# A two-layer encoder kernel: attention units interleaved with half chunks of the value projection, late roots on GpSimd, at most three parts behind a down step

## The chip, the core and the metric

The kernel runs on one core of a Trainium2 chip. The metric is device time of one execution in microseconds. The engines are TensorE (PE, its weight loads PEld), VectorE (DVE), ScalarE (ACT), GpSimd (POOL) and SyncE (SP), which issues the weight transfers. All data is float32.

## What is computed

The input x has 256 positions of 1024 channels. Layer 0 mixes with a recurrent (RG-LRU) and an mLSTM group; layer 1 mixes with differential attention. Each mixer is followed by a mixture of 32 experts, of which each position uses two. What matters here is the attention and what lies around it:

```python
hn = rms_norm(h, norm_mix_g[layer])
q, k, v = jnp.split(hn @ w_qkv, [DIFF_WIDTH, 2 * DIFF_WIDTH], axis=-1)
q = q.reshape(B, S, H, 2, DIFF_QK_DIM)            # 8 heads, 2 components of 64
scores = jnp.einsum('bqhcd,bkhcd->bhcqk', q_blk, k) * scale
scores = scores - slopes * dist                    # distance of the positions
probs = jax.nn.softmax(jnp.where(allowed, scores, -jnp.inf), axis=-1)
diff = probs[:, :, 0] - lam * probs[:, :, 1]
out = jnp.einsum('bhqk,bkhe->bqhe', diff, v)       # v has 128 columns a head
out = rms_norm(out, norm_g) * (1.0 - lambda_init)
h = h + out.reshape(B, S, DIFF_WIDTH) @ w_o
h = h + hierarchical_moe(rms_norm(h, norm_ffn_g[layer]), ...)
```

## The kernel before

All weights stream once from memory in steps of 2 MB (2,097,152 bytes), 104 a layer: 8 for the mixer (in layer 1 six for Q, K and V, `CHUNKS`, and two for the output projection), and for each of 8 batches of 4 experts 8 up steps and 4 down steps. They land in a ring of 9 places (`ring`), three steps a layer in other buffers. SyncE issues them in the order of `load_order`. A place is loaded again once the count `steps_done` says that the step in it (`USER`) has been used; since SyncE waits in order, one late step holds all behind it.

In layer 0 the down steps of the last seven batches (`DEFER`) are deferred and come by output quarter q: `("down", q, j)`, with the addition of their result to the sum one place later (`scatter`). When a quarter of the residual is complete (`rows`), it is transposed (`turn`) and the Q, K and V chunks already multiply the two blocks of 128 rows that it makes (`part`, g the quarter, c the chunk, i its half): the norm's root is left for later. VectorE adds each part in SBUF (L1923 copies the first, L1926 adds). `late_order` writes this order down, with a budget `room` that says how many parts follow a down step; TensorE, VectorE and ScalarE all run through it. Its end is the last quarter: the norm's mean on VectorE (L1519), the root on GpSimd (`inverse_root`, L697), the root spread over all partitions (`spread`, L1551, from L745 on TensorE), then the last parts, with roots multiplied into Q and K on VectorE (`root`, L1930), and the input scaled into `xT` by the root in two halves (`scale`, L1561).

Attention runs by the list `ATTEND`, which all engines follow. For head n: **S** scores on TensorE (L1161), VectorE adds the distances and takes the maxima (L2005, L2011, L2013), ScalarE the exponentials (L1462); **T**: VectorE makes the difference of the two softmaxes (L2020 to L2029), TensorE transposes it (L1170), ScalarE copies that (L1486); **V**: TensorE multiplies by the values (L1179). **P** is one of `PIECES`: P0 to P3 the last quarter of the second halves of Q and K (L1151, VectorE adds and roots, L1991, L1994), P4 and P5 each half of the second value chunk at once, 8 matmuls of 512 columns over all rows from `xT` (`project_N`, L819), copied by ScalarE. **QA** is the squares of head group 0 on ScalarE (L1472), **MA** their mean on VectorE, **TA** the scaling (L2042) and transposition (L1197) of the group, **DA** its copy (L2051), **O0** to **O3** the first half of the output projection, in two (L1205, L903). Behind the list come the squares of group 1, which wait until all eight V are done, the mean, the root on GpSimd, the scaling and `turn_heads(1)` (L1197), then the second half of the projection (L1205, L903), norm and routing. SyncE's step behind the mixer's places waits for these counts; the first step that goes on in the regular way (124) waits for the first up step of layer 1 (L979).

PSUM banks 0 to 3 are given in turn to the names in `FILLS`; `HELD` names keep theirs until `end`. The distance table `dist` of attention is made on GpSimd (L709 to L719), after the fourth root: its scratch space `sp_` lies where layer 0's late buffers lie.

Of the kernel before, what the change touches and what calls it, by code (L numbers as in the profile page):

```python
# [9 lines left out]
ALU = mybir.AluOpType  # L10
# [3 lines left out]
P = 128  # L14
# [115 lines left out]
def late_order(layer):  # L130

    last = DEFER[layer]
    waiting, room, n = [], 0.0, 0
    for q in range(NQ):
        for j in range(last):
            yield ("down", q, j)
            if n > 0:
                yield ("scatter", n - 1)
            n += 1
            if q > 0 and j == 0:  # L140
                yield ("rows", q - 1)
# [48 lines left out]
ATTEND = ("S0 S1 P4 T0 S2 V0 P0 T1 S3 V1 P5 T2 V2 P2 T3 V3 QA S4 S5 P1 P3 MA T4 S6 V4 TA T5 DA S7 V5 O0 T6 O1 V6 "  # L190
          "T7 O2 V7 O3").split()
# [3 lines left out]
def attend_fills():  # L195
    for x in ATTEND:
        if x == "TA":
            yield from ("dy0", "dy1")
        elif x in ("O2", "O3"):
            yield f"mix1.{x[1]}"  # L200
        elif x[0] == "S":
            yield from (f"ds{x[1]}.0", f"ds{x[1]}.1")
        elif x[0] == "T":
            yield f"dt{x[1]}"
        elif x[0] == "P":
            yield PIECES[int(x[1])]

# [10 lines left out]
HELD = ("mix1.2", "mix1.3")  # L218
# [27 lines left out]
def build(nc, x, x_turned, param_cols, gate_bias, block_weights, route_weights, route_bias, lambda_vectors, gate_weights,  # L246
          mixer_slots, moe_slots, final_norm_g, out):
    with ExitStack() as ctx:
# [3 lines left out]
        def sem(name):  # L252
            return ctx.enter_context(nc.semaphore(name))
# [95 lines left out]
        late_sgt = [view(6400 + max(max(DEFER) - 4, 1) * FF + n * TT * P, TT, P) for n in range(max(DEFER))]  # L349
# [112 lines left out]
        q_rooted = sem("q_rooted")  # L462
        xs_filled = sem("xs_filled")
# [202 lines left out]
        def _(pool):  # L666
            steps = [0]

# [33 lines left out]
            inverse_root(rstd)  # L702

            pool.wait_ge(h_ready, TT * NH + TT * NQ)
# [24 lines left out]
        def _(pe):  # L729
# [409 lines left out]
            def piece(i):  # L1139
                name = PIECES[i]  # L1140
                if i >= 4:
                    if i == 4:
                        pe.wait_ge(xT_ready, 2)
                    project_N(s1 + 3, [name], first=i % 2)
                    return
                w = slot_k(s1 + 4 + i // 2)
                wait_free(pe, name)
                for a in range(2):
                    for k in (KT - 2, KT - 1):
                        n = (2 * (i % 2) + a) * P  # L1150
                        ins = pe.matmul(bank_of(name)[:, a * S:(a + 1) * S], w[:, k, n:n + P], raw[:, k, :],  # L1151
                                        start=(k == KT - 2), stop=(k == KT - 1))
                full(ins, name)

# [55 lines left out]
            for x in ATTEND:  # L1210
# [3 lines left out]
                elif x[0] == "P":  # L1214
                    piece(i)
                elif x[0] == "S":
                    if i in (DH // 2, DH // 2 + 2):
                        pe.wait_ge(q_rooted, 6 if i == DH // 2 else 8)
# [30 lines left out]
        def _(act):  # L1249
# [116 lines left out]
            def packed(layer, batch):  # L1366
# [3 lines left out]
                act.wait_ge(hT_full, b + 1)  # L1370
                act.activation(hT_of(layer, batch).rearrange("p f c -> p (f c)"), turn_ps[:, :], ACT.Copy)\
# [123 lines left out]
        def _(dve):  # L1495
# [396 lines left out]
            def late_downs(layer):  # L1892
# [5 lines left out]
                for x in late_order(layer):  # L1898
# [17 lines left out]
                    elif x[0] == "spread":  # L1916
                        spread(1)
# [14 lines left out]
                    elif x[0] == "scale":  # L1932
                        late_wait_read(dve, ("turn", NQ - 1))
                        scaled(1, x[1])
# [50 lines left out]
            def last_part(i):  # L1985
# [149 lines left out]
```

## Time and profile before

| | |
|---|---|
| median of 3 runs | 1186.36 us (1184.75 to 1186.79) |
| profiled execution | 1183.61 us, its span 1181.9 us |
| TensorE matmul busy | 871.4 us (74%), granted clock 0.911 |
| VectorE, ScalarE, GpSimd busy | 226.6, 124.5, 15.1 us |
| weight transfers | 441.63 MB, mean 374 GB/s over the span |
| chain that ended last | "issue" 39%, PE 34%, DMA 23%, DVE 3% |

The profile is of one execution; its own time lies 2.75 us under the median. A timeline row merges neighbouring instructions of one kind on an engine: start, length, count, and in brackets the idle time of the engine before it with what ended it. A matmul's length includes the drain of the array, so the next may start before it ends. Granted clock 1.0 is TensorE's 2.4 GHz, 0.5 its 1.2 GHz.

### The profile page before, as it was taken

How to read it: one execution, taken by the hardware profiler on the slowest of the kernel's cores; microseconds unless marked ns; L12 is line 12 of the kernel's file. 1: busy time of each engine (PE TensorE's matmuls, PEld its weight loads, DVE VectorE, ACT ScalarE, POOL GpSimd, SP SyncE). 2: the span in 40 equal slices, each digit the busy share in tenths (PEclk: the TensorE clock that was granted, in tenths of full speed). 3: DMA queues.
4: the chain of work that ended last, by engine and by line, in shares of the span. 5: the costliest groups of instructions: out<-in, count | busy, mean ns of one | idle time of the engine just before them, and what ended most of it. 6: DMA issues, size and time to landing. Idle time of an engine off the chain costs nothing.

```text
span 1181.9 us, 13953 instructions
## 1 busy us (share of the span) xinstructions
PE 871.4 (74%) x6212; PEld 455.2 (39%) x6212; DVE 226.6 (19%) x494; ACT 124.5 (11%) x322; POOL 15.1 (1%) x34
## 2 busy tenths in 40 slices
PE   7999996956565656497999778997666666576654
PEld 5867453312121213264666454543132313132312
DVE  3744221111011100011216452211000101000001
ACT  1312110000000001101112232000000000000002
POOL 1000000000000000000001000000000000000000
PEclk9999998988898889798999888999898979888888
DMA  9953689999999999999996136899999999999995
GB/s 366 426 231 127 238 350 426 428 427 428 428 428 427 428 429 428 425 429 426 359 424 271 72 143 232 348 429 426 428 429 427 427 428 428 427 428 429 425 427 247
DMA packets 32991, 441.63 MB, mean 374 GB/s; under 512 B 5024, under 2 KB 5152, under 8 KB 6176
## 3 DMA queue, kind: packets, MB, share of 16 engines
q1 hardware_dynamic: 32624, 440.13, 88.9%
q8 instruction: 52, 0.85, 0.3%
q10 hardware_dynamic: 304, 0.56, 0.1%
q14 instruction: 11, 0.09, 0.0%
HBM read 439.63 MB, written 1.05 MB: 373 GB/s over the span
## 4 chain that ended last, share of the span: by engine, by line
issue 39%; PE 34%; DMA 23%; DVE 3%; ACT 0%; POOL 0%; SPq 0%; POOLq 0%; DVEq 0%; ACTq 0%
DMA ring<-in_moe_slots 23%; PE bank L808 5%; PE bank L979 5%; PE bank L950 4%; PE bank L1031 3%; PE bank L903 3%; PE bank L819 2%; PE bank L964 2%; PE bank L1205 1%; PE bank L936 1%; PE bank L760 1%; PE bank L1025 1%; PE bank L1161 1%; PE bank L1179 1%; DMA ring<-in_mixer_slots 1%
## 5 line engine op out<-in xcount | busy, mean ns | idle before, releaser
L979 PE MATMUL bank<-ring,arena 128*32 128x512 f32 x2016 | 286.6, 704 | 174.7 <-DMA ring<-in_moe_slots 163.2
L979 PEld LDWEIGHTS bank<-ring,arena 128*32 128x32 f32 x2016 | 62.0, 120 | 360.1 <-DMA ring<-in_moe_slots 214.4
L950 PE MATMUL bank<-ring,arena 128*32 128x256 f32 x1280 | 83.7, 409 | 22.1 <-DMA ring<-in_moe_slots 17.9
L1855 DVE TENSOR_TENSOR arena<-bank,cols 128x512 f32<-128x512 f32 x32 | 22.1, 692 | 336.4 <-PE bank L936 336.3
L936 PEld LDWEIGHTS bank<-arena,xs 128*128 128x128 f32 x512 | 61.6, 197 | 31.6 <-issue 31.3
L950 PE MATMUL bank<-ring,hx 128*32 128x256 f32 x640 | 47.9, 450 | 34.6 <-DMA ring<-in_moe_slots 33.3
L964 PE MATMUL bank<-arena 128*128 128x256 f32 x256 | 70.5, 403 | 0.0
L936 PE MATMUL bank<-arena,xs 128*128 128x128 f32 x512 | 67.3, 286 | 1.8 <-DVE arena L1868 1.2
L950 PEld LDWEIGHTS bank<-ring,arena 128*32 128x32 f32 x1280 | 40.8, 116 | 60.3 <-DMA ring<-in_moe_slots 24.1
L1369 ACT ACTIVATE arena<-bank 128x512 f32<-128x512 f32 x16 | 9.6, 597 | 513.8 <-PE bank L979 513.8
L808 PE MATMUL bank<-hx,ring 128*128 128x256 f32 x256 | 56.6, 380 | 0.0
L964 PEld LDWEIGHTS bank<-arena 128*128 128x128 f32 x256 | 44.8, 192 | 28.0 <-issue 24.1
L1868 DVE COPY arena<-bank 128x256 f32<-128x256 f32 x16 | 6.8, 425 | 237.1 <-PE bank L989 237.1
L1031 PE MATMUL bank<-xs,ring 128*128 128x256 f32 x224 | 50.9, 379 | 0.9 <-DVE xs L1538 0.9
L808 PEld LDWEIGHTS bank<-hx,ring 128*128 128x128 f32 x256 | 48.3, 190 | 6.8 <-issue 0.4
L1364 ACT ACTIVATE arena<-bank 128x256 f32<-128x256 f32 x64 | 24.6, 384 | 247.1 <-PE bank L950 247.1
L1031 PEld LDWEIGHTS bank<-xs,ring 128*128 128x128 f32 x224 | 42.4, 190 | 7.3 <-DVE xs L1538 1.2
L950 PEld LDWEIGHTS bank<-ring,hx 128*32 128x32 f32 x640 | 21.4, 126 | 57.7 <-DMA ring<-in_moe_slots 38.4
L903 PE MATMUL bank<-ring,xs 128*128 128x512 f32 x96 | 42.5, 594 | 1.3 <-DVE xs L1737 1.3
L1005 PE MATMUL bank<-ident,arena 128*128 128x128 f32 x64 | 10.2, 283 | 35.3 <-DVE arena L1878 35.3
L1926 DVE TENSOR_TENSOR arena<-bank,arena 128x512 f32<-128x512 f32 x26 | 17.9, 690 | 62.1 <-PE bank L1031 50.9
L819 PE MATMUL bank<-ring,hx 128*128 128x512 f32 x64 | 28.2, 596 | 0.0
(254 smaller groups left out, 597.5 us busy)
## 6 DMA issues: line engine op xcount, KB each, us to landing
ring<-in_moe_slots SPq DMA_DIRECT2D x186, 2048.0 KB, 40.6
ring<-in_mixer_slots SPq DMA_DIRECT2D x15, 2048.0 KB, 20.1
arena<-in_moe_slots SPq DMA_DIRECT2D x4, 2048.0 KB, 9.8
hx<-in_moe_slots SPq DMA_DIRECT2D x2, 2048.0 KB, 8.3
ring<-in_mixer_slots SPq DMA_DIRECT2D x2, 1024.0 KB, 8.3
xs<-in_x_turned SPq DMA_DIRECT2D x2, 512.0 KB, 4.1
hx<-in_x SPq DMA_DIRECT2D x2, 512.0 KB, 7.7
out<-xs SPq DMA_DIRECT2D x2, 512.0 KB, 3.1
```

What stands on the lines that cost most here:

```text
L760: ins = pe.matmul(bank_of(name)[:, c * S:(c + 1) * S], w[:, i, k, c * P:(c + 1) * P], raw[:, k, :], start=(k == 0), stop=(k == KT - 1))
L808: ins = pe.matmul(bank_of(name)[:, c * S:(c + 1) * S], w[:, k, n:n + P], xT[:, k, :], start=(k == 0), stop=(k == KT - 1))
L819: ins = pe.matmul(bank_of(name)[:, :], lhs[:, k, t * P:(t + 1) * P], w[:, k, :], start=(k == 0), stop=(k == KT - 1))
L903: ins = pe.matmul(bank_of(f"mix{layer}.{turn}")[:, :], yT[:, k, t * P:(t + 1) * P], slot_k(layer * LAYER_STEPS + 6 + n)[:, k, :], start=(k ...
L936: ins = pe.matmul(gather_ps[part][:, k * P:(k + 1) * P], xs[:, t, kt * P:(kt + 1) * P], sel[:, t, :, :].rearrange("p e c -> p (e c)"), sta ...
L950: ins = pe.matmul(y[e * CAP:(e + 1) * CAP, 0:QUARTER], turned[:, f, e * CAP:(e + 1) * CAP], w[:, e, f, :], start=(f == 0), stop=(f == FT - ...
L964: pe.matmul(acc_of(t, q), sgt_of(layer, b)[:, t, :], y_s[:, no % 2, :], start=False, stop=False, skip_group_check=True).then_inc(scattered, 1)
L979: ins = pe.matmul(hy[half][e * CAP:(e + 1) * CAP, :], xg[buf][:, n, e * CAP:(e + 1) * CAP], slot_e(step)[:, e, half * HALF:(half + 1) * HALF],
L1031: ins = pe.matmul(bank[:, a * S:(a + 1) * S], w[:, k, n:n + P], raw[:, k, :], start=(k == ks[0]), stop=(k == ks[1]))
L1364: act.activation(y_s[:, no % 2, :], hy[no % 2][:, 0:QUARTER], ACT.Copy).then_inc(y_copied, 1)
L1855: dve.tensor_tensor(xg[buf][:, part * GH:(part + 1) * GH, :], gather_ps[part][:, :].rearrange("p (k c) -> p k c", k=GH), cols[:, at:at + G ...
L1926: late_freed(dve.tensor_tensor(v, late_bank(x)[:, :], v, ALU.add), x)
```

## The change

- `late_order`: at most three parts behind one down step. The end of the late order has no more `scale` steps and one root behind each part.
- GpSimd scales `xT` (two instructions of 128x1024) once VectorE has copied the spread root, and multiplies the root into the four partial sums of the second Q and K chunks (128x512) ahead of their last quarter; `P0` to `P3` then multiply `xT` instead of `raw`, and VectorE only adds.
- The value chunk's halves P4 and P5 become A0 A1 and B0 B1, four matmuls of 512 columns each; `ATTEND` is `S0 S1 P0 P2`, then half a chunk between a V and the next T, S5 ahead of QA, and at the end `V6 O2 T7 O3 V7` for `V6 T7 O2 V7 O3`.
- The distance table is made at the start of the late batches of layer 0 instead of behind the fourth root; two buffers move for it and ScalarE waits for it in the late batch 4.

```diff
-            while room >= 1 and waiting:
-                room -= 1
-                yield waiting.pop(0)
+            for _ in range(3):
+                if room >= 1 and waiting:
+                    room -= 1
+                    yield waiting.pop(0)
...
-        todo = [rooted[0], rooted[1], ("scale", 0), rooted[2], ("scale", 1), rooted[3]] + rooted[4:]
         for n, x in enumerate(end[2:]):
-            yield from todo[2 * n:2 * n + 2]
+            yield rooted[n]
             yield x
-        yield from todo[2 * len(end[2:]):]
+        yield from rooted[len(end[2:]):]
...
-ATTEND = ("S0 S1 P4 T0 S2 V0 P0 T1 S3 V1 P5 T2 V2 P2 T3 V3 QA S4 S5 P1 P3 MA T4 S6 V4 TA T5 DA S7 V5 O0 T6 O1 V6 "
-          "T7 O2 V7 O3").split()
+ATTEND = ("S0 S1 P0 P2 A0 T0 S2 V0 A1 T1 S3 V1 B0 T2 S4 V2 B1 T3 S5 V3 QA P1 P3 MA T4 S6 V4 TA T5 DA S7 V5 O0 T6 O1 "
+          "V6 O2 T7 O3 V7").split()
-HELD = ("mix1.2", "mix1.3")
+HELD = ("mix1.2", "mix1.3", "dv2", "dv3")
...
-            inverse_root(rstd)
-            pool.wait_ge(h_ready, TT * NH + TT * NQ)
+            pool.wait_ge(steps_done, up_step(0, first, 0) + 1)
...
+            inverse_root(rstd)
+            pool.wait_ge(spread_copied, 1)
+            for half in range(2):
+                pool.tensor_tensor(xT[:, half * GH:(half + 1) * GH, :], raw[:, half * GH:(half + 1) * GH, :],
+                                   spread_roots[1].unsqueeze(1).broadcast_to([P, GH, S]), ALU.mult)\
+                    .then_inc(xT_scaled, 1)
...
+            for c, i in ((4, 0), (5, 0), (4, 1), (5, 1)):
+                v = part_of_chunk(c, i).rearrange("p (a s) -> p a s", a=2)
+                pool.tensor_tensor(v, v, spread_roots[1].unsqueeze(1).broadcast_to([P, 2, S]), ALU.mult)\
+                    .then_inc(partly_rooted, 1)
...
+            def half_chunk(i, part):
+                name = PIECES[4 + i]
+                if part == 0:
+                    wait_slot(pe, s1 + 3)
+                    wait_free(pe, name)
+                for k in range(part * GH, (part + 1) * GH):
+                    ins = pe.matmul(bank_of(name)[:, :], xT[:, k, i * P:(i + 1) * P], slot_k(s1 + 3)[:, k, :],
+                                    start=(k == 0), stop=(k == KT - 1))
+                if part == 1:
+                    full(ins, name)
...
-                late_wait_read(dve, ("part", NQ - 2, c, i % 2))
+                dve.wait_ge(partly_rooted, {0: 1, 2: 2, 1: 3, 3: 4}[i])
                 wait_full(dve, name)
                 free(dve.tensor_tensor(v, bank_of(name)[:, :], v, ALU.add), name)
-                wait_read(dve, name)
-                v = v.rearrange("p (a s) -> p a s", a=2)
-                dve.tensor_tensor(v, v, spread_roots[1].unsqueeze(1).broadcast_to([P, 2, S]), ALU.mult)\
-                    .then_inc(q_rooted, 1)
```

How the order moves. The operand names are those of buffers (`ring` the weights, `xs` the unscaled turned input, `hx` the residual or xT, `arena` the rest). Lines of the changed kernel lie some 18 to 35 further on.

TensorE, third quarter of the late downs (a down step is x16 of 256 columns with its scatter x2 behind it; L1031, L1025 before and L1049, L1043 after are parts, x4 a Q or K part, x2 a value part). Before:

```order
L1052 MATMUL bank<-ident,hx 128x128 x4
L950 MATMUL bank<-ring,hx 32x256 x16
L964 MATMUL bank<-arena 128x256 x2
L1031 MATMUL bank<-xs,ring 128x256 x16
L1025 MATMUL bank<-ring,xs 128x512 x4
L950 MATMUL bank<-ring,hx 32x256 x16
L964 MATMUL bank<-arena 128x256 x2
L950 MATMUL bank<-ring,arena 32x256 x16
```

The changed kernel:

```order
L1070 MATMUL bank<-ident,hx 128x128 x4
L968 MATMUL bank<-ring,hx 32x256 x16
L982 MATMUL bank<-arena 128x256 x2
L1049 MATMUL bank<-xs,ring 128x256 x12
L968 MATMUL bank<-ring,hx 32x256 x16
L982 MATMUL bank<-arena 128x256 x2
L1049 MATMUL bank<-xs,ring 128x256 x4
L1043 MATMUL bank<-ring,xs 128x512 x4
```

Six parts in a row have become three, the next down step, and the other three.

VectorE behind the last quarter (L1926 and L1960 add a part, L1551 and L1950 copy the spread root, L1930 and L1964 are roots, L1561 scales xT). Before:

```order
L1551 COPY lam_rows<-bank 128x256
L1926 TENSOR_TENSOR arena<-bank,arena 128x512
L1930 TENSOR_TENSOR arena<-arena,lam_rows 128x512 x2
L1926 TENSOR_TENSOR arena<-bank,arena 128x512
L1561 TENSOR_TENSOR hx<-xs,lam_rows 128x1024
L1930 TENSOR_TENSOR arena<-arena,lam_rows 128x512
L1926 TENSOR_TENSOR arena<-bank,arena 128x512
L1561 TENSOR_TENSOR hx<-xs,lam_rows 128x1024
L1930 TENSOR_TENSOR arena<-arena,lam_rows 128x512
L1926 TENSOR_TENSOR arena<-bank,arena 128x512 x2
```

The changed kernel:

```order
L1950 COPY lam_rows<-bank 128x256
L1960 TENSOR_TENSOR arena<-bank,arena 128x512
L1964 TENSOR_TENSOR arena<-arena,lam_rows 128x512
L1960 TENSOR_TENSOR arena<-bank,arena 128x512
L1964 TENSOR_TENSOR arena<-arena,lam_rows 128x512
L1960 TENSOR_TENSOR arena<-bank,arena 128x512
L1964 TENSOR_TENSOR arena<-arena,lam_rows 128x512
L1960 TENSOR_TENSOR arena<-bank,arena 128x512
L1964 TENSOR_TENSOR arena<-arena,lam_rows 128x512
L1960 TENSOR_TENSOR arena<-bank,arena 128x512
```

The two 128x1024 scalings are gone, and each root stands between two additions. They stand on GpSimd now, behind its root L704, with the four partial roots:

```order
L724 MEMSET arena 64x64 x2
L704 TENSOR_TENSOR small<-small 128x2
L730 TENSOR_TENSOR hx<-xs,lam_rows 128x1024 x2
L738 TENSOR_TENSOR arena<-arena,lam_rows 128x512 x4
L704 TENSOR_TENSOR small<-small 128x8 x2
```

TensorE from T1 (L1170, L1194: transposition; L1161, L1185: scores; L1179, L1203: values; L1151: last quarter of Q or K; L819: a value chunk at once; L1174: half of one). Before:

```order
L1170 MATMUL bank<-ident,arena 128x128 x3
L1161 MATMUL bank<-arena 128x128
L1161 MATMUL bank<-arena 128x256
L1161 MATMUL bank<-arena 128x128
L1161 MATMUL bank<-arena 128x256
L1179 MATMUL bank<-arena 128x128 x3
L819 MATMUL bank<-ring,hx 128x512 x8
L1170 MATMUL bank<-ident,arena 128x128 x3
L1179 MATMUL bank<-arena 128x128 x3
```

The changed kernel, from T0:

```order
L1194 MATMUL bank<-ident,arena 128x128 x3
L1185 MATMUL bank<-arena 128x128
L1185 MATMUL bank<-arena 128x256
L1185 MATMUL bank<-arena 128x128
L1185 MATMUL bank<-arena 128x256
L1203 MATMUL bank<-arena 128x128 x3
L1174 MATMUL bank<-ring,hx 128x512 x4
L1194 MATMUL bank<-ident,arena 128x128 x3
L1185 MATMUL bank<-arena 128x128
L1185 MATMUL bank<-arena 128x256
L1185 MATMUL bank<-arena 128x128
L1185 MATMUL bank<-arena 128x256
```

Between the scores of a head and the next transposition there now stand the values and four matmuls of 512 columns, each time.

TensorE at the end of attention (L1205, L903 and L1229, L921 are the output projection, L1197 and L1221 the transposition of a head group). Before:

```order
L1205 MATMUL bank<-ring,xs 128x512 x4
L1170 MATMUL bank<-ident,arena 128x128 x3
L1205 MATMUL bank<-ring,xs 128x512 x4
L1179 MATMUL bank<-arena 128x128 x3
L1170 MATMUL bank<-ident,arena 128x128 x3
L903 MATMUL bank<-ring,xs 128x512 x4
L1179 MATMUL bank<-arena 128x128 x3
L903 MATMUL bank<-ring,xs 128x512 x4
L1197 MATMUL bank<-ident,arena 128x128 x8
L1205 MATMUL bank<-ring,xs 128x512 x8
```

The changed kernel:

```order
L1229 MATMUL bank<-ring,xs 128x512 x4
L1194 MATMUL bank<-ident,arena 128x128 x3
L1229 MATMUL bank<-ring,xs 128x512 x4
L1203 MATMUL bank<-arena 128x128 x3
L921 MATMUL bank<-ring,xs 128x512 x4
L1194 MATMUL bank<-ident,arena 128x128 x3
L921 MATMUL bank<-ring,xs 128x512 x4
L1203 MATMUL bank<-arena 128x128 x3
L1221 MATMUL bank<-ident,arena 128x128 x8
L1229 MATMUL bank<-ring,xs 128x512 x8
```

The last values stand behind all four pieces of the projection, directly ahead of the transposition of group 1.

## Rows read from the trace of the kernel before

**Rows 1.** Page, the span in 40 equal slices of 29.5 us: tenths of DMA busy share.
```profile
DMA  9953689999999999999996136899999999999995
```

**Rows 2.** Windows: busy us by engine, then granted clock, DMA share, GB/s.
```profile
545.00:625.00 80.00, 80.00 (x644) 54.17 (x644) 16.44 (x26) 8.71 (x25) 0.00 (x0) 0.98 0.96 398
640.00:715.00 75.00, 58.81 (x226) 35.82 (x226) 38.21 (x103) 24.15 (x106) 3.29 (x2) 0.86 0.31 122
...
751.00:1150.00 399.00, 266.96 (x2276) 112.08 (x2275) 28.49 (x52) 19.12 (x42) 0.00 (x0) 0.90 1.01 427
```

**Rows 3.** Timeline of the transfer queue: start us, us of issuing, what, count, 600 to 760 us.
```profile
745.52 0.33 SPq L626 DMA_DIRECT2D hx<-in_moe_slots  x1
750.94 8.42 SPq L626 DMA_DIRECT2D ring<-in_moe_slots  x5
```

**Rows 4.** Timeline of TensorE: start us, us, line, operation, count, [idle before <- releaser].
```profile
544.92 3.64 PE L950 MATMUL bank<-ring,hx 128*32 128x256 f32 x32 [6.93 <-DMA ring<-in_moe_slots]
...
638.59 1.55 PE L1161 MATMUL bank<-arena 64*128 64x128 f32 x12 [0.17 <-DVE arena L1926]
640.06 7.13 PE L819 MATMUL bank<-ring,hx 128*128 128x512 f32 x16
647.03 0.49 PE L1170 MATMUL bank<-ident,arena 128*128 128x128 f32 x3
647.46 0.93 PE L1161 MATMUL bank<-arena 64*128 64x128 f32 x8
648.36 0.91 PE L1179 MATMUL bank<-arena 128*128 128x128 f32 x6
649.10 1.89 PE L1151 MATMUL bank<-xs,ring 128*128 128x256 f32 x8
654.31 0.56 PE L1170 MATMUL bank<-ident,arena 128*128 128x128 f32 x3 [3.32 <-DVE arena L2029]
```

**Rows 5.** Timeline of GpSimd, the two sums of the distance table.
```profile
628.37 0.46 POOL L713 TENSOR_TENSOR arena<-arena 128x128 f32<-128x128 f32 x1
...
630.70 0.73 POOL L713 TENSOR_TENSOR arena<-arena 128x256 f32<-128x256 f32 x1
```

**Rows 6.** Line 1930, VectorE roots: ns min/median/max, first and last start.
```profile
L1930 DVE TENSOR_TENSOR arena<-arena,lam_rows x4: 678/680/1159, 630.8 to 636.6; 128x512 f32<-128x512 f32 x4
```

**Rows 7.** Timeline of VectorE, unit of head 3 and the second mean.
```profile
656.57 1.02 DVE L2005 SCALAR_TENSOR_TENSOR arena<-arena,bank 128x384 f32<-128x384 f32 x2 [2.40 <-PE bank L1161]
...
658.81 0.17 DVE L2020 RECIPROCAL small<-small 128x4 f32<-128x4 f32 x1
...
659.80 0.75 DVE L2029 SCALAR_TENSOR_TENSOR arena<-arena,small 128x128 f32<-128x128 f32 x2
...
711.62 0.17 DVE L1519 TENSOR_SCALAR small<-small 128x8 f32<-128x8 f32 x1 [9.43 <-ACT arena L1472]
```

**Rows 8.** Timeline of ScalarE, exponentials of head 3, first square of group 1.
```profile
658.94 0.40 ACT L1462 ACTIVATE arena<-arena,small 128x128 f32<-128x128 f32 x1 [3.48 <-DVE small L2013]
...
660.62 0.19 ACT L1462 ACTIVATION_READ_ACCUMULATOR arena<-arena,small 128x1 f32 x1
...
709.41 0.28 ACT L1472 ACTIVATE arena<-bank 128x128 f32<-128x128 f32 x1 [3.61 <-PE bank L1179]
```

**Rows 9.** Timeline of TensorE from T4 to the output projection.
```profile
686.03 0.88 PE L1170 MATMUL bank<-ident,arena 128*128 128x128 f32 x3 [3.98 <-DVE arena L2029]
...
704.11 0.83 PE L1179 MATMUL bank<-arena 128*128 128x128 f32 x6
...
705.10 3.60 PE L903 MATMUL bank<-ring,xs 128*128 128x512 f32 x8
708.54 0.83 PE L1179 MATMUL bank<-arena 128*128 128x128 f32 x6
...
714.88 1.09 PE L1197 MATMUL bank<-ident,arena 128*128 128x128 f32 x8 [2.08 <-DVE arena L2042]
717.01 10.04 PE L1205 MATMUL bank<-ring,xs 128*128 128x512 f32 x16 [1.04 <-DVE xs L2051]
```

More of the change, by code:

```diff
@@ L206, in attend_fills @@
             yield PIECES[int(x[1])]
+        elif x[0] in "AB":
+            name = PIECES[4 + (x[0] == "B")]
+            yield name if x[1] == "0" else f"end {name}"
 FILLS = (
@@ L348, in build @@
         late_hT = [v.rearrange("p (f c) -> p f c", f=FT) for v in late_hT]
-        late_sgt = [view(6400 + max(max(DEFER) - 4, 1) * FF + n * TT * P, TT, P) for n in range(max(DEFER))]
+        late_sgt = [view(7936 + n * TT * P, TT, P) if n < 5 else view(5632 + (n - 5) * TT * P, TT, P) for n in range(max(DEFER))]
         more = ring[:, 3, 0:TT * D].rearrange("p (t d) -> p t d", t=TT)
@@ L462, in build @@
         q_rooted = sem("q_rooted")
+        spread_copied = sem("spread_copied")
+        xT_scaled = sem("xT_scaled")
+        partly_rooted = sem("partly_rooted")
         xs_filled = sem("xs_filled")
@@ L667, in _ @@
             steps = [0]
+            first = first_late[0]
             def link(ins):
@@ L721, in _ @@
             ins.then_inc(dist_ready, 1)
+            inverse_root(rstd)
[4 more added lines that the diff above has]
+                    .then_inc(xT_scaled, 1)
+            for c in (4, 5):
+                for i in range(2):
+                    late_wait_read(pool, ("part", NQ - 2, c, i))
+            for c, i in ((4, 0), (5, 0), (4, 1), (5, 1)):
+                v = part_of_chunk(c, i).rearrange("p (a s) -> p a s", a=2)
+                pool.tensor_tensor(v, v, spread_roots[1].unsqueeze(1).broadcast_to([P, 2, S]), ALU.mult)\
+                    .then_inc(partly_rooted, 1)
             for half in range(2):
@@ L1137, in _, with last_part @@
             s1 = LAYER_STEPS
-            def piece(i):
+            def last_part(i):
                 name = PIECES[i]
[L1141 to L1145, printed above, removed]
                 w = slot_k(s1 + 4 + i // 2)
@@ L1150, in piece @@
                         n = (2 * (i % 2) + a) * P
-                        ins = pe.matmul(bank_of(name)[:, a * S:(a + 1) * S], w[:, k, n:n + P], raw[:, k, :],
+                        ins = pe.matmul(bank_of(name)[:, a * S:(a + 1) * S], w[:, k, n:n + P], xT[:, k, :],
                                         start=(k == KT - 2), stop=(k == KT - 1))
                 full(ins, name)
+            def half_chunk(i, part):
[8 more added lines that the diff above has]
+                    full(ins, name)
             def unit_scores(hd):
@@ L1214, in _ @@
                 elif x[0] == "P":
-                    piece(i)
+                    if i == 0:
+                        pe.wait_ge(xT_scaled, 2)
+                    last_part(i)
+                elif x[0] in "AB":
+                    half_chunk("AB".index(x[0]), i)
                 elif x[0] == "S":
                     if i in (DH // 2, DH // 2 + 2):
-                        pe.wait_ge(q_rooted, 6 if i == DH // 2 else 8)
+                        copied([f"dq{i // 2}", f"dk{i // 2}"])
                     unit_scores(i)
@@ L1370, in packed @@
                 act.wait_ge(hT_full, b + 1)
+                if layer == 0 and batch == first_late[0] + 4:
+                    act.wait_ge(dist_ready, 1)
                 act.activation(hT_of(layer, batch).rearrange("p f c -> p (f c)"), turn_ps[:, :], ACT.Copy)\
@@ L1480, in _ @@
                     attend_copy(PIECES[int(x[1])])
+                elif x in ("A1", "B1"):
+                    attend_copy(PIECES[4 + (x == "B1")])
                 elif x[0] == "S":
@@ L1916, in late_downs @@
                     elif x[0] == "spread":
-                        spread(1)
+                        dve.wait_ge(root_spread, 2)
+                        dve.tensor_copy(spread_roots[1], root_ps[:, 0:S]).then_inc(spread_copied, 1)
+                        dve.wait_ge(spread_copied, 1)
                     elif x[0] == "part":
@@ L1931, in late_downs @@
                             .then_inc(q_rooted, 1)
-                    elif x[0] == "scale":
-                        late_wait_read(dve, ("turn", NQ - 1))
-                        scaled(1, x[1])
             def dense(layer):
```

## The prediction

> **What bounds the kernel.** I read the slices of the page first, then five stretches as windows, then the transfer queue, then TensorE. The slices [rows 1] show the DMA engines full from the 7th slice to the end, except for a hole in slices 22 to 26, about 620 to 768 us. From 751 to 1150 us the windows give 427 GB/s at a full DMA share [rows 2]; between 640 and 715 us it is 122 GB/s. A weight step is 2.097 MB, so 4.91 us at 427 GB/s. The queue [rows 3] shows where the hole ends: a step issued at 745.52 has landed by 750.4, and the next burst starts at 750.94, when the first up step of layer 1 has been consumed. Behind it the queue never runs dry, so **the end of the kernel is that moment plus a constant**, and a change is worth what it moves that moment. What leads there is one chain through TensorE: attention, output projection, norm, routing. I call S, T, V the scores, transposition and values of a head, P the last quarters of Q and K, and (new) A, B the halves of the two value chunks, as the list ATTEND does.
>
> **Late downs, three parts at most.** TensorE waits 6.93 us for a transfer at 544.92 [rows 4] and works without a pause from 545 to 625 us [rows 2]. The edit moves parts from behind one down step to behind the next, as the first piece of order shows; by the next down steps the same set has been done. Ring places come free a few microseconds earlier, but transfers up to 562 us come from a full queue, so the one awaited at 544.92 lands when it did. Nothing waits for transfers after that. I cost it at nothing; the cover is the full queue before 545 and TensorE's own work after.
>
> **Roots on GpSimd.** Two scalings of xT (128x1024) and four partial roots (128x512) go to GpSimd. Its price for two inputs: 0.46 us for 128 columns and 0.73 for 256 [rows 5], a slope of 2.1 ns a column, so my estimate is 2.34 us for 1024 and 1.27 for 512, together 9.8 us from 629.1 (the spread root is copied at about 629.0). VectorE keeps four roots. Before, the roots take 0.68 us, but the first of them, from 630.81, took 1.16 [rows 6]: GpSimd's 128x256 ran beside it until 631.43, and the root ended at 631.97, 0.54 us after that. So the two exclude each other while both read SBUF. The Trainium skill (SBUF — State Buffer, section "SBUF: two separate sides") says so too: an exclusive lock for the whole instruction, against a VectorE instruction with two SBUF inputs when GpSimd reads SBUF; by that rule this edit costs more than the work that it takes off VectorE, and the trace agrees with 1.16 us. Walking it, with the two taking turns: scaling to 631.44, root to 631.97, scaling to 634.31, root to 634.85, partial root to 636.1, root to 636.6, partial root to 637.9, root to 638.45, last addition to 639.05. The second half of S0 waits for that addition, and so starts at 639.15 against 638.59 [rows 4]: **0.56 us lost**. Without exclusion it would be 0 (VectorE then has 1.3 us of work a part against TensorE's 1.74); P0 needs xT scaled at 640.6, ready at 634.3. The distance table that GpSimd computed at 627 to 631 moves to layer 0's experts, where transfers bound the time: nothing.
>
> **The units up to T4.** From the end of S1 (640.06) to T4 (686.03) it was 45.97 us, with TensorE waiting for VectorE 3.32 us at 654.31, and again before other T's. Full-clock prices, start to start [rows 4]: T 0.43, S 0.90, V 0.74, P 1.74 (1.89 less the overlap of its end), a whole value chunk 6.97 and so a half 3.49. In the new order (second piece) T follows S of the next head after V and a half chunk: 0.74 + 3.49 = 4.23 us of cover. VectorE needs from the end of S (656.47) to the end of its difference (660.55) [rows 7] 4.08 (it starts 0.1 us behind S, at 656.57), and 0.14 more until T: 4.22. So the waits vanish, just. ScalarE must copy each T behind an exponential and a copy of a value chunk, which makes V wait some 0.1 us. To the end of S5: 2 P + 4 halves + 4 (T + S) + 3 V = 3.48 + 13.96 + 5.32 + 2.22 = 24.98, with three small waits 25.3. Then T4 hangs on a chain that the order does not hide, since ScalarE squares head group 0 (QA) behind the exponential of S5, and the mean of those stands before T4's difference on VectorE: 2.47 until the exponential starts (656.47 to 658.94), 1.9 for it (to 660.81), 2.21 for the squares (709.41 to the mean at 711.62), 0.17 for the mean, 1.74 for the difference (658.81 to 660.55), 0.14 to T and a few hand-overs [rows 7, 8]: 8.7 in all. TensorE comes to T4 at 29.5 and waits until 34.0: 4.5 us against 3.98 before. **Gain 45.97 - 34.0 = 11.9 us.** With the waits the half-clock stretches in 640 to 680 should go as well; they are inside these 45.97.
>
> **The last heads.** From T4 to V6 the order is the same, 18.08 us [rows 9]. Before, V7 stood ahead of O3, whose 3.44 us covered the squares of group 1; now V7 is last (third piece). V6, T7 and O2 take 4.43 (704.11 to 708.54), O3 3.44, so V7 starts 25.95 after T4, against 22.51: **3.44 us lost**. From V7 to the transposition of group 1 it stays 6.34 (708.54 to 714.88), now all idle. That longer pause should leave the eight transposes there at half clock, 1.09 us becoming about 2: **1.0 us lost**. The 16 matmuls behind took 10.04 us against 6.97 for 16 of that size at full clock [rows 4, 9], and I leave them so.
>
> **Sum.** 11.9 - 0.56 - 3.44 - 1.0 = 6.9, say 7 us earlier. The profiled execution took 1183.61 us (span 1181.9), the median of the runs is 1186.36; the same 7 us off either: 1176.6 and **1179.4**. (A measurement can tell about 0.2%, 2.4 us.)
>
> **Rivals.**
> 1. *Faster still, 1175.8*: no exclusion (0.56) and the 16 matmuls at full clock (3.07). For it: TensorE is busier ahead. Against: the pause before them is longer. Chance 0.12.
> 2. *Units not hidden, 1181.8*: 4.23 against 4.22 us leaves nothing; if ScalarE's two copies or VectorE come 0.8 us late at each of three heads, 2.4 us is given back. Chance 0.08.
> 3. *GpSimd keeps the port, 1184.9*: it does not take turns but runs all six, to 639.2. Then VectorE does four roots and three additions from there, S0's second half starts at 644.6, the loss is 6.0 instead of 0.56 and the gain 1.5. For it: its instructions wait for nothing between them. Against: in the row at 630.81 VectorE went ahead at once, though what followed on GpSimd there was a fill that reads nothing. Chance 0.10, mostly within 0.2%.
> 4. *Slower, 1189.9*: the same, with GpSimd at its small-instruction rate (0.46 us for 128 columns), 3.7 and 1.84 us apiece: held to 644.2, last root at about 648.3, loss 11, so 3.5 us slower. It turns slower from the point where the last root ends later than 638.45 + 6.9 = 645.3. Against: the slope between the two GpSimd rows. Chance 0.06. The Trainium skill (GPSIMD Engine Reference, section "4.1 Engine selection") advises against two-input elementwise work on GpSimd as about twice as slow; its measured 4497 ns for 2048 columns would put 1024 at some 2.3 us as an estimate, and the sum at this forecast.
> 5. *No change, 1186.4*: transfers, not the chain, set the moment, so that the hole only moves. Against: 0.5 us of empty queue before 750.94, and 122 GB/s before it. Chance 0.04.
>
> **The numbers.** The forecast has 0.60 and, for its own part, 1177 to 1182. The range takes in rivals 1 to 3, and what it leaves out is rivals 4 and 5 and tails: 1175.5 to 1184.9. Faster: 0.60 + 0.12 + 0.08 + 0.02 of rival 3; same: 0.08 + 0.04; slower 0.06.
>
> **What would show it.** Steps right: no wait over 0.3 us before T1, T2, T3; T4 some 34 us after the end of S1 with one wait near 4.5 us; six GpSimd rows near 2.3 and 1.3 us in turns with four roots of VectorE, each lengthened; V7 to the transposition 6.3 us with TensorE idle for over 5; the burst of transfers near 744. Wrong: the burst moved by under 3 or over 11 us, root rows of 0.68 us beside GpSimd, S0 after 641, a GpSimd 128x1024 over 3 us, or transfers that are not full behind the burst.

## The result, and the profile after

The changed kernel takes 1174.44 us (median of 4 runs, 1173.58 to 1176.61), the kernel before beside it 1186.57 (4 runs, 1184.75 to 1186.79): **ratio 0.9904, 95% interval 0.9887 to 0.9921**. The medians differ by 12.1 us (the ratio, which is one of means, stands for 11.4 us) where 7.0 was forecast, and 1174.44 lies 1.1 us below the low end of the range. The profiled execution took 1174.43 us, its span 1172.7.

The page's line of DMA slices shows the same hole, shorter and shallower than in [rows 1]:

```profile
DMA  9963689999999999999997327899999999999995
```

The windows, where transfers are hidden (first), where the chain leads (second), and where transfers bound the time (third); columns as in [rows 2]:

```profile
545.00:625.00 80.00, 79.64 (x641) 54.01 (x642) 16.04 (x25) 8.71 (x25) 0.00 (x0) 0.97 0.98 403
640.00:715.00 75.00, 62.44 (x250) 36.56 (x247) 38.24 (x103) 24.06 (x107) 4.25 (x3) 0.89 0.41 159
742.00:1140.00 398.00, 269.15 (x2276) 112.73 (x2275) 28.49 (x52) 19.12 (x42) 0.00 (x0) 0.88 1.01 427
```

Behind the burst nothing changed: 427 GB/s at a full DMA share. The transfer queue, the rows that answer to [rows 3]:

```profile
736.34 0.33 SPq L632 DMA_DIRECT2D hx<-in_moe_slots  x1
741.88 11.85 SPq L632 DMA_DIRECT2D ring<-in_moe_slots  x7
```

The burst starts at 741.88 instead of 750.94, and from it to the end of the span it is 430.8 us against 431.0 before. So the end is still the burst plus a constant. The chain can then be measured from one anchor, the down step whose weights TensorE waits for (544.92 before, 545.36 now; called the awaited down step), to the burst: 206.02 us before, 196.52 now, **9.5 less**.

TensorE, the rows that answer to [rows 4, 9]; the row at 640.84 is P0, what follows S1:

```profile
545.36 3.64 PE L968 MATMUL bank<-ring,hx 128*32 128x256 f32 x32 [6.80 <-DMA ring<-in_moe_slots]
...
638.68 2.24 PE L1185 MATMUL bank<-arena 64*128 64x128 f32 x16 [0.75 <-DVE arena L1964]
640.84 3.72 PE L1164 MATMUL bank<-hx,ring 128*128 128x256 f32 x16
...
653.41 0.52 PE L1194 MATMUL bank<-ident,arena 128*128 128x128 f32 x3
...
674.41 0.52 PE L1194 MATMUL bank<-ident,arena 128*128 128x128 f32 x3 [4.08 <-DVE arena L2056]
...
691.22 0.83 PE L1203 MATMUL bank<-arena 128*128 128x128 f32 x6
...
699.09 0.83 PE L1203 MATMUL bank<-arena 128*128 128x128 f32 x6
705.43 1.97 PE L1221 MATMUL bank<-ident,arena 128*128 128x128 f32 x8 [5.51 <-DVE arena L2069]
708.28 9.60 PE L1229 MATMUL bank<-ring,xs 128*128 128x512 f32 x16 [0.87 <-DVE xs L2078]
717.71 3.60 PE L921 MATMUL bank<-ring,xs 128*128 128x512 f32 x8
```

T1 (653.41), and T2 and T3 likewise, carry no bracket: the waits of 3.32 us are gone. Up to T4 one wait is left, 4.08 us at T4 itself. GpSimd and VectorE while the roots are made, for [rows 5, 6]:

```profile
629.60 5.11 POOL L730 TENSOR_TENSOR hx<-xs,lam_rows 128x1024 f32<-128x1024 f32 x2 [2.13 <-DVE lam_rows L1950]
634.68 6.30 POOL L738 TENSOR_TENSOR arena<-arena,lam_rows 128x512 f32<-128x512 f32 x4
```

```profile
631.34 1.17 DVE L1964 TENSOR_TENSOR arena<-arena,lam_rows 128x512 f32<-128x512 f32 x1
...
633.03 2.24 DVE L1964 TENSOR_TENSOR arena<-arena,lam_rows 128x512 f32<-128x512 f32 x1
...
637.47 1.16 DVE L1964 TENSOR_TENSOR arena<-arena,lam_rows 128x512 f32<-128x512 f32 x1
```

The durations of the two GpSimd lines (minimum, median, maximum in ns) are in these rows:

```profile
L730 POOL TENSOR_TENSOR hx<-xs,lam_rows x2: 2355/2576/2798, 629.6 to 631.9; 128x1024 f32<-128x1024 f32 x2
...
L738 POOL TENSOR_TENSOR arena<-arena,lam_rows x4: 1268/1714/1717, 634.7 to 639.7; 128x512 f32<-128x512 f32 x4
```

A VectorE root takes 1.15 to 2.24 us beside GpSimd, against 0.68 without it, and GpSimd's instructions are lengthened as well (2.80 us against 2.36 for 1024 columns, 1.71 against 1.27 for 512). The mean that stands ahead of T4, for [rows 7], and the squares of group 0 that it waits for, for [rows 8]:

```profile
672.43 0.17 DVE L1551 TENSOR_SCALAR small<-small 128x8 f32<-128x8 f32 x1 [1.30 <-ACT arena L1502]
```

```profile
670.25 0.25 ACT L1502 ACTIVATE arena<-bank 128x128 f32<-128x128 f32 x1
...
672.16 0.23 ACT L1502 ACTIVATION_READ_ACCUMULATOR arena<-bank 128x1 f32 x1
```

### The profile page after: what moved, and what is told of

The parts are those of the page before. It is cut to its first block, busy times and chain, and to the rows that moved or that the text cites. A ratio compares the mean times of both kernels' runs of the same rounds, so it can differ in the third digit from the quotient of the medians.

```text
span 1172.7 us, 13956 instructions
## 1 busy us (share of the span) xinstructions
PE 869.7 (74%) x6212; PEld 453.3 (39%) x6212; DVE 224.2 (19%) x488; ACT 124.4 (11%) x322; POOL 26.5 (2%) x40
## 4 chain that ended last, share of the span: by engine, by line
issue 39%; PE 34%; DMA 23%; DVE 2%; ACT 1%; POOL 0%; SPq 0%; POOLq 0%; DVEq 0%
DMA ring<-in_moe_slots 23%; PE bank L826 5%; PE bank L997 5%; PE bank L968 4%; PE bank L921 4%; PE bank L1049 3%; PE bank L982 2%; PE bank L1229 1%; PE bank L954 1%; PE bank L778 1%; PE bank L837 1%; PE bank L1174 1%; PE bank L1043 1%; PE bank L1185 1%; DMA ring<-in_mixer_slots 1%
## 5 line engine op out<-in xcount | busy, mean ns | idle before, releaser
L1049 PE MATMUL bank<-xs,ring 128*128 128x256 f32 x224 | 50.9, 379 | 0.9 <-DVE xs L1570 0.9
L1049 PEld LDWEIGHTS bank<-xs,ring 128*128 128x128 f32 x224 | 42.4, 190 | 6.9 <-DVE xs L1570 1.2
L921 PE MATMUL bank<-ring,xs 128*128 128x512 f32 x96 | 42.5, 594 | 1.3 <-DVE xs L1769 1.3
L704 POOL TENSOR_TENSOR small<-small 128x2 f32<-128x2 f32 (+1 forms) x8 | 8.4, 1053 | 1081.3 <-DVE small L1551 1081.3
L1960 DVE TENSOR_TENSOR arena<-bank,arena 128x512 f32<-128x512 f32 x26 | 17.9, 689 | 65.0 <-PE bank L1049 53.8
```

The lines of the kernel that those rows point to most:

```text
L921: ins = pe.matmul(bank_of(f"mix{layer}.{turn}")[:, :], yT[:, k, t * P:(t + 1) * P], slot_k(layer * LAYER_STEPS + 6 + n)[:, k, :], start=(k ...
L1049: ins = pe.matmul(bank[:, a * S:(a + 1) * S], w[:, k, n:n + P], raw[:, k, :], start=(k == ks[0]), stop=(k == ks[1]))
L1960: late_freed(dve.tensor_tensor(v, late_bank(x)[:, :], v, ALU.add), x)
```

## The experiments

Lengths of the chain below are always from the awaited down step to the burst. The experiments ran in four groups, each on one chip beside its own runs of the kernel before, and every ratio is to those.

**The kernel before, unchanged**, once more.

> The kernel before, unchanged, profiled once more. Theory 1 (the profiled execution of before was a fast one of its kind, since 1183.61 us lies 1.1 us under the fastest unprofiled run): the ratio is 1 within 0.2%, and this profile's span lies nearer 1184.5 us, with the difference in stretches where TensorE runs at half clock behind a wait. Theory 2 (a profile of this kernel always takes 2 to 3 us less than its median): span again near 1181.9 us, and the same would then hold for the changed kernel, whose profile took 1174.43 against a median of 1174.44.

Ratio 1.0004 (0.9993 to 1.0015), 1185.42 us over 10 runs, beside 21 shared runs with median 1184.33. Its chain is 206.57 us. So the chain of the first profile was no outlier, and the median of 1186.57 was one: the 44 runs of the kernel before that stand beside the four groups have a median of 1184.82. Three of the four first runs took 1186.36 us or more, and only 5 of these 44 and 10 runs together. That is rare for chance alone; what set those first runs apart is not shown.

**Three parts at most, alone.**

```diff
-            while room >= 1 and waiting:
-                room -= 1
-                yield waiting.pop(0)
+            for _ in range(3):
+                if room >= 1 and waiting:
+                    room -= 1
+                    yield waiting.pop(0)
```

> The kernel before with at most three parts behind a down step, nothing else. By the prediction nothing: ratio 1 within 0.2%, TensorE's wait at 544.9 us unchanged, the hole of the transfers moved from 562 to 570 us to a little later. Rival: earlier free places bring 1 to 3 us (the part of the result that the chain from 545 us on does not explain).

Ratio 0.9995 (0.9985 to 1.0004), chain 206.58: nothing that the times can tell, as costed. TensorE's wait at the awaited down step is 6.79 us, against 6.93 in [rows 4].

**The new order of the units alone**, all roots on VectorE, the rest of the change undone:

```diff
-            yield rooted[n]
+            yield from todo[2 * n:2 * n + 2]
...
-                        dve.tensor_copy(spread_roots[1], root_ps[:, 0:S]).then_inc(spread_copied, 1)
+                        spread(1)
```

> The kernel before with the new list of units and half chunks, V7 last, all roots and scalings still on VectorE. Theory 1 (the order of the units is the whole gain, GpSimd's roots give next to nothing): S1 ends as before, T0 waits about 0.5 us more for VectorE's two roots, the roots of P1 and P3 are hidden behind the squares QA; 9 us faster by the chain, ratio 0.990 to 0.993. Rival (the freed VectorE is what lets the T's follow without a wait): waits of 0.6 us or more at T0 and T4 on top, 6 us or less, ratio 0.995.

Ratio 0.9937 (0.9920 to 0.9953), chain 197.65. T0 waits 0.86 us, since VectorE is still at the roots, and T1 to T3 not at all. This part alone is about 7.5 us by its ratio (8.6 by its chain, against the mean of 206.3 before), most of the gain.

**The roots on GpSimd alone**, with the old list, whole value chunks and the old rule for parts:

```diff
-ATTEND = ("S0 S1 P0 P2 A0 T0 S2 V0 A1 T1 S3 V1 B0 T2 S4 V2 B1 T3 S5 V3 QA P1 P3 MA T4 S6 V4 TA T5 DA S7 V5 O0 T6 O1 "
-          "V6 O2 T7 O3 V7").split()
+ATTEND = ("S0 S1 P4 T0 S2 V0 P0 T1 S3 V1 P5 T2 V2 P2 T3 V3 QA S4 S5 P1 P3 MA T4 S6 V4 TA T5 DA S7 V5 O0 T6 O1 V6 "
+          "T7 O2 V7 O3").split()
```

> The changed kernel with the old list of units, whole value chunks and the old parts: GpSimd's roots alone. Theory 1: S1 ends 0.2 us later, one root of 0.7 us less on VectorE ahead of T1 and T3 and two ahead of T4, so their waits of 3.32, 3.32 and 3.98 us shrink by 0.7, 0.7 and 1.4: 2.5 us faster, ratio 0.998. Rival: nothing or slower, as the lengthened roots at the end of the late order cost as much.

Ratio 0.9973 (0.9960 to 0.9986), chain 203.63, so 2.4 to 2.9 us shorter. Two of its TensorE rows:

```profile
655.50 0.52 PE L1198 MATMUL bank<-ident,arena 128*128 128x128 f32 x3 [2.59 <-DVE arena L2060]
...
684.67 0.88 PE L1198 MATMUL bank<-ident,arena 128*128 128x128 f32 x3 [3.12 <-DVE arena L2060]
```

Each wait in the units is 0.73 to 0.86 us shorter than in [rows 4, 9] (3.32, 3.98), since VectorE has roots less to make there; at T4 1.4 us had been expected, and 0.86 came. The new order hides those waits anyway, so the two gains by ratio (7.5 and 3.2 us) don't add up to the whole (9.3 below).

**GpSimd waits until VectorE's roots are done.**

```diff
+            pool.wait_ge(q_rooted, 4)
```

> The changed kernel with GpSimd's six instructions held back until VectorE's four roots are done, so the two do not meet there. Theory (they exclude each other): VectorE's roots take 0.68 us each again instead of 1.15 to 2.24, the GpSimd rows shorten to 2.3 and 1.3 us apiece where VectorE has no instruction with two SBUF inputs, S0 starts some 0.3 to 0.5 us earlier, and P0 waits for xT until about 642.5 (near 2 us). Rival (GpSimd and VectorE only share bandwidth, or the long rows come from waits): rows keep their lengths.

One run, 1180.65 us, chain 202.97. VectorE's four roots take 0.68 us each and S0 starts at 636.86 without a wait, so the lengthening is GpSimd's doing. But now `xT` is late, and P0 waits for it and then takes 6.67 us, where it is 3.72 in the changed kernel; the granted clock from 641.40 to 647.90 is 0.54:

```profile
641.40 6.67 PE L1165 MATMUL bank<-hx,ring 128*128 128x256 f32 x16 [2.05 <-POOL hx L731]
```

What the contention costs is read best from a mark shortly ahead of it, the start of the norm's root on GpSimd (`inverse_root` of the last quarter), to the end of S1. The rows of that root in the kernel before, the changed kernel and this run:

```profile
626.24 0.70 POOL L697 TENSOR_TENSOR small<-small 128x2 f32<-128x2 f32 x1 [478.94 <-DVE small L1519]
...
626.77 0.71 POOL L704 TENSOR_TENSOR small<-small 128x2 f32<-128x2 f32 x1 [418.02 <-DVE small L1551]
...
626.17 0.71 POOL L704 TENSOR_TENSOR small<-small 128x2 f32<-128x2 f32 x1 [416.41 <-DVE small L1552]
```

To the end of S1 it is 13.82 us before, 14.07 in the changed kernel, and 13.18 without the contention (641.40 - 2.05 - 626.17). So the contention costs 0.9 us, and two scalings less on VectorE win 0.64. Late `xT` and the half clock cost the 0.9 us and 6 us more (202.97 against a mean of 197.0).

**The old end of the list on the changed kernel.**

```diff
-          "V6 O2 T7 O3 V7").split()
+          "V6 T7 O2 V7 O3").split()
```

> The changed kernel with the last heads in the old order, V6 T7 O2 V7 O3. Theory (V7 last costs 3.44 us, and a half-clock transposition of group 1 about 0.9 more): T4 to V6 unchanged, V7 3.44 us earlier, TensorE's wait ahead of the transposition 2.1 instead of 5.5 us; 3.4 to 4.4 us faster than the changed kernel, so a ratio to before 0.003 to 0.0037 lower than after_again. Rival: the clock falls in another place and gives it back, under 2 us.

1172.3 us, ratio 0.9898 (0.9882 to 0.9915), against 1175.12, 0.9921 (0.9905 to 0.9938) for the changed kernel in the same group; the slowest of its four runs (1172.84) is faster than the fastest of the changed kernel's (1174.24). The chain, 194.30, is 3.4 us shorter than the changed kernel's there (197.68). From V6 to V7 it wins the forecast 3.44 us and from the transposition to the 16 matmuls another 0.72, and 0.8 us come back in four other stretches, none of them over 0.3. The row of the transposition:

```profile
705.10 1.09 PE L1221 MATMUL bank<-ident,arena 128*128 128x128 f32 x8 [2.07 <-DVE arena L2069]
```

The wait is 2.07 us again instead of 5.51, and the eight transposes take 1.09 instead of 1.97: both as costed. **This part of the change is a loss.**

**The mean behind T4.** `MA` moves from ahead of T4 to behind it, so that T4's difference does not wait for the squares.

```diff
-ATTEND = ("S0 S1 P0 P2 A0 T0 S2 V0 A1 T1 S3 V1 B0 T2 S4 V2 B1 T3 S5 V3 QA P1 P3 MA T4 S6 V4 TA T5 DA S7 V5 O0 T6 O1 "
+ATTEND = ("S0 S1 P0 P2 A0 T0 S2 V0 A1 T1 S3 V1 B0 T2 S4 V2 B1 T3 S5 V3 QA P1 P3 T4 MA S6 V4 TA T5 DA S7 V5 O0 T6 O1 "
```

> The changed kernel with the mean of head group 0 behind T4's difference on VectorE (QA P1 P3 T4 MA S6), ScalarE's order as it is. Theory (T4's wait of 4.1 us is the chain exponential of S5, squares, mean, difference): the difference then starts behind P3's addition, some 1.4 us earlier, T4 as well, and V4 still waits for ScalarE behind the squares; 1 to 1.5 us faster than the changed kernel. Rival (ScalarE alone holds T4): nothing.

1175.45 us, ratio 0.9919 (0.9902 to 0.9936): the expected 1 to 1.5 us can't be told from the changed kernel in the times, though T4's wait is shorter:

```profile
673.62 0.87 PE L1194 MATMUL bank<-ident,arena 128*128 128x128 f32 x3 [2.59 <-DVE arena L2056]
```

1.49 us of wait are gone and 0.35 come back in this row, which runs at half clock (0.87 against 0.52). From the end of S1 to T4 it is 32.08 us against 33.57. But T4 to V6 (18.16) and the 16 matmuls (9.56) vary by as much between executions of the changed kernel, so its chain is 196.61, inside the changed kernel's own 196.52 to 197.68. So T4's difference did stand behind the mean, and this accounts for 1.5 of the 4.08 us.

**T4 ahead of the squares, group 0 squared ahead of S5's exponentials**, and the old end of the list:

```diff
+ATTEND = ("S0 S1 P0 P2 A0 T0 S2 V0 A1 T1 S3 V1 B0 T2 S4 V2 B1 T3 V3 T4 QA P1 MA S5 P3 V4 TA S6 T5 DA S7 V5 O0 T6 O1 "
+          "V6 T7 O2 V7 O3").split()
```

> The changed kernel with T4 ahead of the squares, and they and their mean ahead of S5 (T3 V3 T4 QA P1 MA S5 P3 V4 TA S6 T5), and V6 T7 O2 V7 O3 at the end. Theory (the 4.1 us wait at T4 comes from ScalarE's squares behind the exponential of S5 and VectorE's mean ahead of T4's difference): no wait over 1 us at T4, the transposition of group 0 some 5.5 us and T5 some 3 us earlier; with the end 6 to 8 us faster than the changed kernel, ratio to before about 0.986. Rival: the next unit then waits as long for VectorE, and only the 3.4 to 4.4 us of values_first remain.

1169.21 us, ratio 0.9878 (0.9862 to 0.9895), chain 191.29. T4 waits no more, but T5 does:

```profile
680.83 0.90 PE L1194 MATMUL bank<-ident,arena 128*128 128x128 f32 x3 [4.72 <-DVE xs L2078]
```

S6's maxima stand ahead of T5's difference on VectorE, which ends at 680.16, and the copy `DA` behind it ends the wait, so the wait moved one head on, as the rival said. Against the changed kernel the chain is 6.4 us shorter, in the expected 6 to 8. But 1.7 us of the 3.0 against values_first lie in the 16 matmuls (7.10 us against 8.80), which ran at full clock, and 0.5 ahead of the end of S1, where the two kernels are the same.

**S6 behind T5, heads 6 and 7 in pairs.**

```diff
+ATTEND = ("S0 S1 P0 P2 A0 T0 S2 V0 A1 T1 S3 V1 B0 T2 S4 V2 B1 T3 V3 T4 QA P1 MA S5 P3 V4 TA T5 DA S6 V5 S7 O0 O1 "
+          "T6 T7 V6 V7 O2 O3").split()
```

> squares_early with T5 and its copy ahead of S6, and S7 O0 O1 T6 T7 V6 V7 O2 O3 at the end, so that two pieces of the projection cover the differences of the last two heads and two the squares of group 1. Theory (its 4.7 us wait at T5 is VectorE's maxima of S6 queued ahead of T5's difference, and the 2.1 us ahead of the last transposition is what one O3 does not cover): T5 some 5 us earlier, no wait over 1.5 us behind it, the transposition of group 1 some 8 us earlier than in squares_early, ratio to before 0.980 to 0.983. Rival: ScalarE's exponentials of S6 and S7 set the end, and 3 us or less are gained.

**1164.29 us, ratio 0.9814 (0.9793 to 0.9835), which beats both kernels.** Chain 185.42, 5.9 us shorter than in squares_early; the expected ratio was 0.980 to 0.983. TensorE:

```profile
677.80 0.74 PE L1194 MATMUL bank<-ident,arena 128*128 128x128 f32 x3 [0.87 <-DVE arena L2056]
...
698.75 1.04 PE L1221 MATMUL bank<-ident,arena 128*128 128x128 f32 x8
700.82 7.11 PE L1229 MATMUL bank<-ring,xs 128*128 128x512 f32 x16 [1.04 <-DVE xs L2078]
```

V7 stands ahead of both O2 and O3, so the transposition of group 1 has no wait left, and what follows runs at full clock.

**The same list, all roots on VectorE** (the edits of the new order alone, and this list).

> late_heads with the old late end: roots and scalings on VectorE, nothing on GpSimd, parts unlimited. Theory (pipe_only and the changed kernel differ by 1.1 us in the chain: 0.9 at T0, the rest hidden): within 2 us of late_heads, a ratio to before of 0.982 to 0.984. Rival (with the squares' wait gone, VectorE's roots of P1 and P3 lie bare): 3 us or more slower than late_heads.

1164.45 us, ratio 0.9828 (0.9812 to 0.9844); chain 186.89, 1.5 longer. The intervals of the two overlap: with the units in this order, GpSimd's roots bring next to nothing that the times can show. TensorE's wait ahead of the transposition of group 0 is 2.97 us here against 1.71, but the awaited down step itself starts at 544.73 against 546.67, and a chain from there leaves that out. In the nine profiles with GpSimd's roots and the moved distance table it starts at 545.85 in the mean (545.10 to 546.78), in the five others at 545.20 (544.73 to 545.72). Whether the moved table or the spread makes this 0.65 us is not shown; no run has the table moved alone.

**The changed kernel, twice more.**

> The changed kernel, unchanged, against many runs of before on one chip. Theory 1 (the chain from 544.92 us on is 9.5 us shorter in the profiles, and the rest of the measured 12.1 us was the spread of before's four runs, 31 further ones of which have a median of 1184.3 to 1185.4): ratio 0.991 to 0.993, 8 to 10.5 us. Theory 2 (something outside that chain is faster as well): ratio 0.9905 or less, 11 us or more, with both medians 1 us off the first ones at most.

> The changed kernel once more, in five rounds, since its first interval (0.9887 to 0.9921) and its second (0.9905 to 0.9938) leave open whether the change is worth 9.4 or 11.4 us. Theory 1 (the chain: 9.5 us less from 544.92 us to the burst): ratio 0.992 within 0.001. Theory 2 (2 us more, from outside the chain): 0.9905 or less. The profile shows a third time how long T4 to V6 takes with the same instructions (16.81 and 18.90 us so far), and how much of TensorE's work there is at half clock.

Ratios 0.9921 (0.9905 to 0.9938; 1175.12 us) and 0.9924 (0.9911 to 0.9938; 1175.84 us). Chains 197.68 and 196.80. With the first four, its 13 runs have a median of 1175.78. Three TensorE rows of the first of these, T4, V6 and the 16 matmuls:

```profile
674.74 0.87 PE L1194 MATMUL bank<-ident,arena 128*128 128x128 f32 x3 [4.08 <-DVE arena L2056]
...
693.64 0.83 PE L1203 MATMUL bank<-arena 128*128 128x128 f32 x6
...
710.70 8.60 PE L1229 MATMUL bank<-ring,xs 128*128 128x512 f32 x16 [0.88 <-DVE xs L2078]
```

From T4 to V6 this is 18.90 us, where the first profile of the same program has 16.81; T4's own row is 0.87 here and 0.52 there. For the 16 matmuls it is the other way round, 8.60 against 9.60.

## Why the prediction missed, by its own steps

The chain in stretches from start to start, in us: two profiles of the kernel before, three of the changed kernel, and the difference of their means beside the forecast.

| stretch | before | after | difference | forecast |
|---|---|---|---|---|
| awaited down step to the end of S1 | 95.14, 95.45 | 95.48, 95.55, 95.22 | +0.12 | +0.56 |
| end of S1 to T4 | 45.97, 46.02 | 33.57, 33.57, 33.57 | -12.4 | -11.97 |
| T4 to V6 | 18.08, 18.20 | 16.81, 18.90, 18.25 | -0.2 | 0 |
| V6 to V7 | 4.43, 4.43 | 7.87, 7.87, 7.87 | +3.44 | +3.44 |
| V7 to transposition | 6.34, 6.34 | 6.34, 6.34, 6.34 | 0 | 0 |
| transposition to projection | 2.13, 2.13 | 2.85, 2.85, 2.84 | +0.7 | +1.0 |
| 16 matmuls | 9.88, 9.95 | 9.43, 8.44, 8.54 | -1.1 | 0 |
| from there to the burst | 24.05, 24.05 | 24.17, 24.16, 24.17 | +0.1 | 0 |
| whole | 206.02, 206.57 | 196.52, 197.68, 196.80 | **-9.3** | **-7.0** |

- **What bounds the kernel**: held. The burst moved, transfers behind it are full, the constant stayed. Rival 5 (no change) is out.
- **Late downs**: nothing beyond the noise, measured alone (0.9995, 0.9985 to 1.0004).
- **Roots on GpSimd**: the mechanism held. The two exclude each other and take turns. The uncontended rows, 2.36 and 1.27 us, are the estimates of 2.34 and 1.27. The Trainium skill (SBUF — State Buffer, section "SBUF: two separate sides") has it as a lock for a whole instruction; the trace agrees, with roots of 1.16 us beside GpSimd and 0.68 when GpSimd waits until they are done. The loss was put at 0.56 us. From the awaited down step it is hidden in a spread of 0.3, but from the start of the norm's root to the end of S1 it is 0.25 us: 13.82 in both profiles before, 14.07 or 14.08 in all three after. "Without exclusion it would be 0" was wrong: roots_before shows 0.64 us won there, and the exclusion itself costs 0.9. Rivals 3 and 4, in which GpSimd keeps the port, are out: no root took longer than 2.24 us, and S1, with S0 ahead of it, is over at 640.84.
- **Units up to T4**: held, 33.57 against 34.0. T1 to T3 wait for nothing listed, so rival 2 is out. TensorE came to T4 after 29.5 us, as forecast, and its wait is 4.08 (forecast 4.5), behind exponentials, squares and mean in that order; mean_behind takes 1.49 us off it.
- **The last heads**: the loss of 3.44 us is exact in every profile of the changed kernel, and values_first gives it back. The transposes came at half clock as said, 1.97 us; with the shorter lead to the matmuls it cost 0.72, not 1.0.
- **"The same, 18.08 us"** from T4 to V6: **failed in the profile of the result**. The order is the same, the clock was not: T4 and S6 took 0.52 and 0.93 us there, at full clock, where the row of T4 before has 0.88. This gave 1.27 us in that execution, and took 0.2 and 0.8 in the other two. An unchanged order has no fixed price while half of it runs at either clock.
- **The 16 matmuls, "I leave them so"**: **this term was mis-sized**, 9.43, 8.44 and 8.54 against 9.88 us. Rival 1 had them at full clock (3.07 us less), with the longer pause ahead of them as the argument against. The pause was longer, 5.51 us against 2.08, and the clock came back sooner all the same. The experiments say it more widely: behind a wait of 2.07 or 2.08 us the row of the 16 took 7.10 (squares_early), 8.80 (values_first), and 10.04 to 10.11 in four profiles with the old order of heads; behind one of 5.50 or 5.51 us it took 8.49 to 9.72 in six. So the argument from the length of the pause was wrong; what decides it was not settled.
- **The sum and the range**: the sum of 7.0 was short by 2.3 us, 1.1 of it in the 16 matmuls, 0.4 each in the units and the exclusion, 0.3 in the transposes. That alone would have stayed in the range: 1186.36 - 9.3 = 1177.1. The other 2.8 of the 12.1 us are in no stretch of the chain. **The second failed step is the base of the sum**, the median of three runs, 1186.36, where 44 later runs of the same kernel have 1184.82. The result's own four runs then had 1174.44, where 13 have 1175.78; 1184.82 and 1175.78 differ by 9.0 us, which the chain explains. So most of what was left over is in the few runs of the first comparison; why they lay apart is not shown. The range's low end had rival 1 in it and nothing for the spread; the own time of the profiled execution, 2.75 us below the median, had pointed at it. It is luck that 1175.78 is the time of rival 1: it had no exclusion and all 16 matmuls at full clock, and there was exclusion (0.9 us), and the matmuls took 8.4 to 9.4 us against 6.97.

## What to carry to other kernels

Measure the moment that sets the end, and price a change as what it moves that moment, one stretch from start to start at a time; the steps priced so from rows came out within half a microsecond, while those taken over as "the same" moved by up to 1.4 us wherever half-clock rows lay in them. Where the start of a stretch varies by itself, take a later mark: the loss of 0.25 us at the roots shows only so. Closing one wait in such a chain moves it to the next unit (T4's to T5 here), so look at what stands ahead on VectorE for the next two units, and keep long TensorE work behind the last values, where squares, mean and root need cover. When the median and the profiled execution differ by more than a third of the forecast gain, that difference belongs in the range.

## What the hardware did that was not expected

- The same program ran the same stretch in 16.81, 18.90 and 18.25 us, with the same waits (4.08, then 2.09 to 2.11) in front and in it; the rows that differ are matmuls at half clock in one execution and at full clock in another.
- Over 44 runs of the kernel before, the 20 with a mean granted clock of 0.903 or less have a median of 1185.24 us, the 8 above 0.908 one of 1184.12. The relation is weak (correlation -0.28), so the mean clock may account for 1 us of the spread of 4 (1182.61 to 1186.59), but this doesn't show it.
- GpSimd's scaling reaches small VectorE work too. In roots_before, VectorE's operation on 128x4 maxima took 0.93 and 0.39 us beside GpSimd, against 0.17 in the changed kernel. The longer one ends (641.37) when GpSimd's two scalings do (636.69 + 4.66 = 641.35):

```profile
640.44 0.93 DVE L2041 TENSOR_SCALAR small<-small 128x4 f32<-128x4 f32 x1
...
643.44 0.39 DVE L2041 TENSOR_SCALAR small<-small 128x4 f32<-128x4 f32 x1
```
